# A tuned encoder layer on eight cores: the first RMS norm moved from 128-frame tiles to whole 512-frame chunks

## The diff under test

All of the first norm is now done by chunks, with 128x512 blocks (one block of features, all four tiles) where it took whole tiles. ACT still squares by tiles, but into two buffers (the halves of the h buffer that chunk j+1 will fill); POOL's trees write their sums side by side into `acc1`; PE sums the whole chunk with one fp32 matmul of 512 columns; ACT takes one Ln and one Exp of 512 columns (`root1`); DVE multiplies block by block (`times_root(j, k)`, 8 per chunk) and shifts the odd blocks, ACT shifts the even ones. Three tables say at which step and in which slot of it these stand ("k", "q", "sum", "gain", "end"). For chunk 1 the squares stand at steps 4 and 5 of chunk 0, the rest at steps 6 and 7; for chunks 2 and 3 the squares stand in the GLU steps and the rest in steps 4 to 7; the samples' norm stands at steps 4 and 6 of chunk 3. x tiles are loaded four at a time into whole-chunk buffers. At the start all eight products of chunk 0 stand behind the fifth to eighth cast, and all four casts of GLU weights stand ahead of the first GLU.

```diff
-    def steps_of(j):
-        return ((3, 4, 6, 7), (3, 5, 6, 7), (4, 6, 7, 7)) if j == 0 else ((0, 2, 4, 5), (1, 3, 4, 5), (2, 4, 5, 6))
+    def squares_at(j):
+        return (4, 4, 5, 5) if j == 0 else (0, 1, 2, 3)
+    def sum_at(j):
+        return 6 if j == 0 else 4
+    MULT = [{(6, "end"): (0, 1), (7, "sum"): (2,), (7, "gain"): (3, 4), (7, "end"): (5, 6, 7)}] + 3 * [
+        {(4, "end"): (0, 1), (5, "sum"): (2,), (5, "gain"): (3,), (6, "sum"): (4,), (6, "gain"): (5,), (6, "end"): (6,),
+         (7, "sum"): (7,)}]
+    SHIFT_ODD = [{(7, "sum"): (1,), (7, "gain"): (3,), (7, "end"): (5, 7)}] + 3 * [
+        {(5, "gain"): (1,), (5, "end"): (3,), (6, "end"): (5,), (7, "gain"): (7,)}]
+    SHIFT_EVEN = [{(7, "k"): (0,), (7, "q"): (2,), (7, "end"): (4, 6)}] + 3 * [
+        {(5, "k"): (0,), (5, "q"): (2,), (6, "q"): (4,), (7, "k"): (6,)}]
...
 def sync_program(e):
-        load_x(4)
         e.wait_ge(*at("mod", 7))
         e.wait_ge(*at("mod", 6))
         e.dma_start(out=w_qk32_1, in_=I["w_qk"][1]).then_inc(*sig("w_qk1", by=16))
         e.wait_ge(*at("w_u_cast", 3))
         e.dma_start(out=w_qk32_0, in_=I["w_qk"][0]).then_inc(*sig("w_qk0", by=16))
-        load_x(5)
+        for t in range(4, 8):
+            load_x(t)
...
 def scalar_program(e):
+        def root1(j):
+            n = chunks[j][1]
+            e.wait_ge(*at("ns1", j))
+            e.activation(out=acc1[:, 0:n], in_=bank(7)[:, 0:n], func=AF.Ln, scale=1.0 / D, bias=eps_t).then_inc(
+                *sig("rstd_act.ln1", j))
+            e.wait_ge(*at("rstd_act.ln1", j))
+            e.activation(out=acc1[:, 0:n], in_=acc1[:, 0:n], func=AF.Exp, scale=-0.5).then_inc(*sig("rstd_act.r1", j))
...
                     head_square(i, 1)
+                    shift_even(j, s, "k")
                     head_root(i, 1)
                     head_square(i, 0)
+                    if s == sum_at(j) and nxt:
+                        root1(j + 1)
+                    shift_even(j, s, "q")
                     head_root(i, 0)
...
 def vector_program(e):
         for g in range(8):
             e.wait_ge(*at(f"wa{W_ORDER[g]}"))
             e.tensor_copy(out=wa8[W_ORDER[g]], in_=wa32[W_ORDER[g]]).then_inc(*sig("wa_cast", g))
-            if g < 4:
-                times_root(g, xbuf(g), xbuf(g), rstd[g % 2], "")
+            if g >= 4:
+                times_root(0, 2 * g - 8)
+                times_root(0, 2 * g - 7)
...
+        cast_u(0)
         e.wait_ge(*at("A1"))
...
-        cast_u(0)
-        cast_u(1)
+        for c in range(1, 4):
+            cast_u(c)
...
+                        if qk == 1:
+                            multiply(j, s, "sum")
+                            shift_odd(j, s, "sum")
                     e.wait_ge(*at("pool.G", i, 1))
...
+                    multiply(j, s, "gain")
+                    shift_odd(j, s, "gain")
                     e.wait_ge(*at("pool.G", i, 0))
...
                     if s > 4:
                         heads_k(i - 1)
+                    multiply(j, s, "end")
+                    shift_odd(j, s, "end")
+                    if j == 3 and s == 6:
+                        samples_norm()
 def tensor_program(e):
+        def norm_sum1(j):
+            n = chunks[j][1]
+            if j > 0:
+                e.wait_ge(*at("aug_dve.cum", j - 1))
+            e.wait_ge(*at("pool.tree", tiles_of[j][-1]))
+            mm(bank(7)[:, 0:n], ones, acc1[:, 0:n], True, True).then_inc(*sig("ns1", j))
...
         def forget(j):
-            e.wait_ge(*at("h_hi", tiles_of[j][-1]))
+            e.wait_ge(*at("h_hi", j, 7))
             if j < 4:
-                e.wait_ge(*at("h_lo", tiles_of[j][-1]))
+                e.wait_ge(*at("h_lo", j, 6))
```

More of the change, by code:

```diff
@@ L163, in emit @@
     z.at -= 16384
-    w_qk, w_v, w_f = z((8, 1024), BF16), z((8, 512), BF16), z((64,), BF16)
+    w_qk, w_v = z((8, 1024), BF16), z((8, 512), BF16)
     sqk = z((1024,), F32)
     kout, vout = z((512,), F32), z((512,), F32)
-    rstd = [z((128,), F32) for _ in range(2)]
+    acc1 = z((512,), F32)
+    assert z.at <= 114176
     z.at = 114176
@@ L172, in emit @@
     ZB = z.at
-    xring = [z((8, 128), F32) for _ in range(3)]
-    sqx = z((8, 128), F32)
+    xodd = z((4, 8, 128), F32)
     Gqk = z((1024,), F32)
@@ L686, in modulate_lo @@
-        def modulate_lo(t, src, dst, gA, gB, tag):
-            if t == 16:
-                return
-            e.wait_ge(*at("xr" + tag, t))
-            for k in range(4):
-                e.activation(out=dst[:, k], in_=src[:, k], func=AF.Identity, scale=gA[:, k, 0:1],
-                             bias=gB[:, k, 0:1]).then_inc(*sig("h_lo" + tag, t))
+            e.wait_ge(*at(f"xp{t % 4}", t))
+            if t % 4 >= 2:
+                e.wait_ge(*at("pool.tree", t - 2))
+            elif t >= 8:
+                e.wait_ge(*at("v_ps", 4 * (t // 4 - 1) - 1))
@@ L694, in scalar_program, with shift_even @@
+        def shift_even(j, s, slot):
+            for k in SHIFT_EVEN[j].get((s, slot), ()) if j < 3 else ():
+                e.wait_ge(*at("xn", j + 1, k))
+                e.activation(out=hT[(j + 1) % 2][:, k].rearrange("p (i t) -> p i t", i=4), in_=xblock(j + 1, k),
+                             func=AF.Identity, scale=A1[:, k, 0:1], bias=B1[:, k, 0:1]).then_inc(*sig("h_lo", j + 1, k))
         for t in range(4):
             square(t)
-            root(t, rstd[t % 2], sum_bank(t), "")
+        root1(0)
@@ L778, in scalar_program @@
                         heads_q(i - 1)
+                    shift_even(j, s, "end")
         for n in range(LAST):
@@ new lines, in times_root, with multiply, shift_odd @@
+        def times_root(j, k):
+            if k == 0:
+                e.wait_ge(*at("rstd_act.r1", j))
+            x = xblock(j, k)
+            e.tensor_tensor(out=x, in0=x, in1=acc1.rearrange("p (i t) -> p i t", i=4), op=ALU.mult).then_inc(
+                *sig("xn", j, k))
+        def multiply(j, s, slot):
+            for k in MULT[j].get((s, slot), ()) if j < 3 else ():
+                times_root(j + 1, k)
+        def shift_odd(j, s, slot):
+            for k in SHIFT_ODD[j].get((s, slot), ()) if j < 3 else ():
+                e.wait_ge(*at("xn", j + 1, k))
+                e.tensor_scalar(out=hT[(j + 1) % 2][:, k].rearrange("p (i t) -> p i t", i=4), in0=xblock(j + 1, k),
+                                scalar1=A1[:, k, 0:1], scalar2=B1[:, k, 0:1], op0=ALU.mult, op1=ALU.add).then_inc(
+                    *sig("h_hi", j + 1, k))
```

183 lines of the change are left out of this document (73 added, 110 removed).

## The computation

```python
def _rmsnorm(x, g):
    y = x32 * lax.rsqrt(jnp.mean(x32 * x32, axis=-1, keepdims=True) + EPS)
    return (y * g.astype(jnp.float32)).astype(x.dtype)

def _mixer_inputs(x, shift, scale, norm1_g, w_in, b_f, q_norm_g, k_norm_g):
    h = _rmsnorm(x, norm1_g) * (1 + scale) + shift
    z = h @ w_in
    u_a, u_g, q, k, v, f = jnp.split(z, ...)
    u = u_a * jax.nn.sigmoid(u_g)
    q = _rmsnorm(q.reshape(b, t, N_HEADS, HEAD_DIM), q_norm_g)
    k = _rmsnorm(k.reshape(b, t, N_HEADS, HEAD_DIM), k_norm_g)
    logf = jax.nn.log_sigmoid((f + b_f).astype(jnp.float32))
```

## Baseline

| what | value |
|---|---|
| device time, median of 3 runs | 1125.09 us (1120.99 to 1127.11) |
| the profiled execution: time, and span of its slowest core | 1127.35 us, 1125.8 us |
| spans of the 8 cores | 1114.8 to 1125.8 us |
| busy share of the span: PE, DVE, ACT, POOL | 85%, 35%, 38%, 20% |
| entrance stage of the slowest core (start to the samples' forget gate) | 0 to 274.5 us |

### Profiler output for the unedited kernel

The page is one execution under the profiler, slowest core; times in us unless marked ns, Lnnn a source line. Parts: engine busy times, 40 slices in busy tenths (PEclk is TensorE's granted clock), DMA queues, the critical chain, the costliest instruction groups (busy, mean ns, idle before and its releaser), DMA issues.

```text
span 1125.8 us, 20274 instructions; the slowest of 8 cores (1114.8 to 1125.8 us)
## 1 busy us (share of the span) xinstructions
PE 955.0 (85%) x7138; PEld 465.8 (41%) x7138; DVE 397.0 (35%) x747; ACT 433.3 (38%) x713; POOL 227.7 (20%) x302
## 2 busy tenths in 40 slices
PE   0358788888578779797698888999999999999998
PEld 0224334345344334344343344444444444444453
DVE  2665565654222652535235443222211222111111
ACT  2245666565345666677835552111111111000000
POOL 2225344534513232221042330000000000000000
PEclk9979889999689989898888999999999999999999
DMA  9885423122957457572984122454422220531311
GB/s 280 299 261 143 113 80 109 47 76 78 88 119 144 100 118 134 127 117 32 198 260 150 75 85 38 94 94 85 84 39 38 38 39 1 187 129 59 132 57 56
DMA packets 59475, 123.93 MB, mean 110 GB/s; under 512 B 21104, under 2 KB 33904, under 8 KB 55280
## 3 DMA queue, kind: packets, MB, share of 16 engines
q1 hardware_dynamic: 51600, 82.15, 24.2%
q0 software_dynamic: 7200, 36.29, 18.5%
q10 hardware_dynamic: 576, 4.19, 1.2%
HBM read 122.98 MB, written 26.33 MB: 133 GB/s over the span
## 4 chain that ended last, share of the span: by engine, by line
PE 54%; ACT 13%; SPq 9%; DVE 8%; issue 8%; DMA 4%; POOL 3%; ACTq 1%; DVEq 0%; POOLq 0%
PE ps L1317 54%; SPq L414 9%; DVE arena L1062 2%; POOL arena L633 2%; ACT arena L727 1%; DVE arena L925 1%; ACT arena L847 1%; ACT arena L673 1%; DMA arena<-xt 1%; DMA arena<-w_qk 1%; ACT arena L787 1%; ACT arena L691 1%; DMA arena<-w_ada 1%; ACT arena L736 1%; DVE arena L1229 1%
## 5 line engine op out<-in xcount | busy, mean ns | idle before, releaser
L1317 PE MATMUL ps<-arena 128*128 128x512 bf16 (+6 forms) x6802 | 935.1, 308 | 147.8 <-DVE arena L943 28.7
L1317 PEld LDWEIGHTS ps<-arena 128*128 128x128 bf16 (+1 forms) x6802 | 445.7, 101 | 629.4 <-issue 281.0
L787 ACT ACTIVATE arena<-ps 128x1024 bf16<-128x1024 f32 (+1 forms) x160 | 139.4, 893 | 86.0 <-PE ps L1317 84.4
L1243 DVE TENSOR_TENSOR arena<-ps,arena 128x512 bf16<-128x512 f32 (+1 forms) x110 | 63.9, 596 | 241.5 <-PE ps L1317 223.3
L859 ACT ACTIVATE arena<-ps 128x512 f32<-128x512 f32 (+1 forms) x110 | 57.2, 521 | 232.3 <-PE ps L1317 231.5
L1309 DVE SCALAR_TENSOR_TENSOR arena<-ps,arena 128x512 f32<-128x512 f32 x32 | 23.9, 751 | 127.7 <-PE ps L1317 117.6
L576 POOL DMA_DIRECT2D arena<-w_gu x11 | 5.8, 532 | 240.6 <-PE ps L1317 240.2
L633 POOL TENSOR_TENSOR arena<-arena 128x512 f32<-128x512 f32 x28 | 36.5, 1304 | 86.0 <-ACT arena L831 84.1
L507 POOL TENSOR_TENSOR arena<-arena 128x512 f32<-128x512 f32 (+1 forms) x34 | 35.4, 1042 | 84.3 <-ACT arena L739 84.3
L482 POOL TENSOR_TENSOR arena<-arena 128x512 f32<-128x512 f32 (+1 forms) x17 | 24.9, 1467 | 68.9 <-ACT arena L673 68.9
L1062 DVE TENSOR_REDUCE arena<-arena 128x8 f32<-128x512 f32 (+1 forms) x34 | 23.2, 683 | 34.2 <-ACT arena L727 34.2
(11 more groups left out here) (125 smaller groups left out, 515.8 us busy)
## 6 DMA issues: line engine op xcount, KB each, us to landing
arena<-xt SPq DMA_DIRECT2D x32, 512.0 KB, 9.7
arena<-w_gu POOLq DMA_DIRECT2D x11, 1024.0 KB, 9.2
arena<-arena SPq DMA_DIRECT2D x256, 33.8 KB, 3.9
arena<-w_ada POOLq DMA_DIRECT2D x16, 512.0 KB, 6.9
x_scratch<-arena SPq DMA_DIRECT2D x16, 512.0 KB, 4.6
arena<-x_scratch SPq DMA_DIRECT2D x16, 512.0 KB, 7.2
yp<-arena SPq DMA_DIRECT2D x32, 256.0 KB, 2.0
arena<-w_ada ACTq DMA_DIRECT2D x4, 1024.0 KB, 15.5
```

Source lines behind the costliest of these rows:

```text
L787: e.activation(out=PT[n % 3][:, 0:w], in_=bank(pair(n), 1024)[:, 0:w], func=AF.Exp).then_inc(*sig("pt", n))
L1243: e.tensor_tensor(out=hid(f, ci), in0=bank(bank_of("up", f, ci))[:, 0:n], in1=sil[k % 2][:, 0:n], op=ALU.mult).then_inc(*sig("hid", f, ci))
L1317: return e.matmul(out=out, lhsT=lhsT, rhs=rhs, start=start, stop=stop, skip_group_check=True)
```

## Timing with the edit

The kernel now needs 0.91% less time.

The changed kernel takes 1115.6 us (median of 19 runs) against 1125.61 us for the kernel before (19 runs on the same chips); the ratio is 0.9909, with an interval from 0.9898 to 0.9921. Medians here are over all runs, ratios over those in the fast state alone (in the others one half of the chip shows a lower granted clock). The profiled execution took 1114.77 us with a span of 1113.2 us, 12.6 less than the execution on which the sum was made. That agreement with the sum is chance: the slowest core is core 2 before and core 3 after, and of the 12.6 only 9.0 lie ahead of the samples' logits (274.50 to 265.54), the other 3.6 behind them, which the change leaves alone. The cores of one execution differ by some microseconds.

What follows compares the result with a forecast made beforehand. No engine bounds the whole entrance; weights and casts pace its start, DVE the q/k/v steps. Terms -3.9, -6.5, -8.4, -0.7, +2.4 and three times +1.5 sum to -12.6 us: median 1112.5, range 1105 to 1120.

Steps and rivals of the forecast that it cites:

- A: Start, to PE's first q/k/v matmul: 77.2 instead of 81.06, so -3.9 us, between 0 and -6.
- P: Start of PE's first q/k/v matmul, predicted near 77 us, not 81.
- B: Chunk 0's q, k, v and chunk 1's GLU, 67.2 us before: -6.5 us, plus 1.5 for collisions.
- C: From chunk 1's first reduce to chunk 2's, 54.95 us before: 46.5, so -8.4, plus 1.5 for collisions.
- collisions: DVE's products slowed beside POOL's instructions: 1.5 us lost per chunk in B, C and D, between 0 and 6.
- D: From chunk 2's first reduce to chunk 3's, 47.2 us before: -0.7 us, plus 1.5 for collisions.
- E: Chunk 3's tiles: the samples' three 128x512 instructions at the end of one add 2.4 us.
- No clock of its own: Attention behind the entrance starts from its results, so the entrance's gain should reach the end; 0 us change there.
- Rival 1: DVE's gaps between reduces and before q's product take everything, no collisions: -17.1 us, 1108.0; chance 0.22.
- Rival 2: The start does not move, because the q/k half lands as now: A = 0, 1116.4 us; chance 0.13.
- Rival 3: DVE and POOL shut each other out at each meeting, 12 instructions losing 0.5 us each: +13, 1138; chance 0.06.
- Rival 4: PE stays at the low clock (1.2 GHz) through each GLU, 3 x 12 us: 1148 us; chance 0.04.

Runs made afterwards that it cites:

- The late square: Changed kernel with ACT squaring the samples' tile in step 3 of chunk 3 instead of step 0; 1110.89 us, ratio 0.9863 to the kernel before.
- the run that priced the gaps: Changed kernel with idle products and one shift added in the gaps of chunk 3's tiles; 27.46 to 27.48 us to the samples' logits, against 26.55 to 26.57.
- the versions that bring the logits to 256.3, 255.3 and 253.0: Changed kernel: samples' square later, their DVE instructions in gaps (1110.23 us); also x tiles 8 to 11 loaded later (1109.82); also another table for chunks 2, 3 (1107.42).

## Review

### Why the prediction was right or wrong

**The sign and the range held**; the median is 3.1 us above the predicted one, and the profiled execution's agreement with the sum is chance, as the table of means shows.

**A, the start: the size held, the reason in part.** P moved by 4.2 where I had 3.9. I had the load landing at 74 just in time for DVE's casts. It landed at 73.6 on the mean, and DVE was free at 72.9, so on six cores the load came last. That the two end close together was right; that the early GLU casts bring the last half much earlier was not: asked for 11 us later, it landed 0.9 later. The root was there as predicted (36.0; DVE's first product by it starts at 35.56), and the earlier scale A1 behind it (45.7 on the mean instead of 48.0) came with the earlier GLU and the earlier load of v, which stand behind it in the program. I had not seen that DVE's forget sums stood beside POOL's tree of tile 4 before, nor that the tree would move out of their way.

**B, chunk 0: the place held, the sum was 1.8 too small.** Tile 1's gains did wait behind two trees, and PE's forget gate with the first block took 7.01 (predicted 6.75) after an idle time of 12.23 us. The sum over a tile took POOL 2.7 where I took the 3.6 of the earlier trace rows, so on core 3 tile 3 began 27.0 after P (I had 29.6); the stall on the store, which I had not seen, gave this back there, and its last shift ended 39.1 after P (38.9). Core 3 is one of the slower ones here, with 61.7 from P to chunk 1's first reduce where the mean is 60.2.

**C: right to 0.1, from two errors that cancel.** The bare 46.5 and 1.5 for collisions make 48.0. On core 3 the period is 48.32. The steps up to the last tile took 22.2 (I had 21.7), the rest to PE's start 4.5 (4.2), and the forget gate with its block 6.49 (5.6). So collisions cost at most 0.5 to 0.8 and not 1.5, and the other part is PE, which idled 4.6 us first and not 3:

```profile
164.78 6.49 PE L1352 MATMUL ps<-arena 128*128 128x8 bf16 x48 [4.59 <-DVE arena L958]
```

**D failed.** The step that failed reads: "Loads of four tiles at once have a chunk's length to land", with "SP's new waits for h stand ahead of stores that DVE asks for later". I had asked of SP's new wait who stands behind it on SP, and not who waits for the load that stands there. The samples' load goes out only when chunk 3's h is complete, and the square that reads it stands at the very next step. The late square took back 4.1 of the 4.3.

**E held** at 2.4, and the runs with these instructions in gaps show that 2.1 of it were avoidable.

**"No clock of its own" behind the entrance held only roughly.** From the samples' logits to the end the mean is 1.4 longer after the change, but it is 845.2, as before, in the run that priced the gaps, so this difference is not established. In the versions that bring the logits to 256.3, 255.3 and 253.0 it is 848.3, 847.6 and 848.2. Most of that lies in the attention stage, between its first exponential and the first residual: 274.6 before, 275.1 after, 276.4 to 277.1 in those three. The length goes with TensorE's granted clock there: of the forty cores of these five executions, the ten at 0.86 to 0.88 took 278.0 on the mean and the eight at 0.91 or 0.92 took 274.2; the means by kernel are 0.90 before and after and 0.88 to 0.89 in the three. So some 2 to 3 us of what the entrance gained were lost behind it in those versions, beside a lower clock. That the clock is the cause is not shown, and what lowered it is open; no run here was made for it.

**The rivals.** Rival 1 (the gaps take everything) was about as near as my 1.5: between the reduces it holds, ahead of the product for q not. Rival 2 (the start does not move) fell. Rival 3 fell at 0 and 0.3 per instruction. Rival 4 fell: after the idle time PE was granted 0.52 of full speed on the mean of 5 us, close to the lower of the two levels (1.2 GHz), but full speed again within the GLU:

```profile
160.00:165.00 5.00, 0.41 (x13) 0.28 (x11) 3.36 (x6) 2.96 (x8) 1.79 (x3) 0.79 0.05 19
165.00:170.00 5.00, 5.00 (x41) 2.20 (x38) 2.90 (x7) 2.07 (x4) 3.06 (x6) 0.52 0.88 229
170.00:175.00 5.00, 5.00 (x36) 2.77 (x35) 1.50 (x4) 3.39 (x5) 1.22 (x3) 1.00 0.41 75
```

### What to carry to other kernels

When a load moves later in its queue, look for its first reader and for what stands behind that reader on its own engine: twice here a square of about 1 us or less that waited for a late tile held up the sigmoid behind it, and with it the chunk; in chunk 3 moving the square alone took the loss away, with the load left as it was. Price a gap by what the neighbour engine does in it: the same product cost 0 in one gap, 0.3 in the other and 0.6 behind the tile (from its start to that of the next instruction in the rows above). Where a transfer and an engine's own chain end within a microsecond of each other on the mean, as at this start, count on how many cores each of them comes last before expecting a gain from moving one.

### What the runs showed that I had not expected

Asking for the last 2 MB of weights 10.8 us later moved their use by 1 us on core 3 (73.59 to 74.60), as the transfers ahead of them were still under way. Holding 2 MB of x tiles back moved it by 0.05 us (73.59 to 73.64).

Shortening the q, k, v piece of a chunk did not shorten the chunk by as much: 2.6 us fewer there came with 1.3 more in the GLU behind it, which ran at a granted clock of 0.88 instead of 0.92 with PE busy throughout.
